# An MLP of split fp32 products: openings and down-phase loads in another order, low parts of the fourth operand sum on VectorE

## What was changed

Openings: the first two weight units of layer 0's MLP get a place of their own and are loaded during the projection; GpSimd makes their sums; the running sum of squares and the low parts of the operand sums (products 0 to 3 during the projection, product 6 after it) move from GpSimd to VectorE and are made tile by tile; operand rows lie in other places (SIDES), so that more can be made while the projection still reads its own; the mean of squares is made in one piece of 1024 columns and one of 64, after the third and the sixth product. Passage and down phase: the hidden rows of block 0 and the down weights are loaded through ScalarE's queue; the last combinations of hidden rows, their parts and stores are made during the first turns of the down phase. Layer 1 has the same edits in its projection (VectorE's are shown; in GpSimd's the low parts and running sums are removed and the weight sums added, in ScalarE's the high parts are reordered in the same way).

```diff
--- before.py
+++ after.py
@@ -2220,6 +2220,11 @@
 U_END = U_MLP[1] + 2 * UPS + DOWNS
 
 
+def load_count(u):
+
+    return 16 * (u // 2 + 1 - (u > U_MLP[0] + 1))
+
+
 W_REC = KD
 W_REC_OUT = W_REC + 2 * KD
 R_OUT = 0
...
@@ -2251,11 +2256,12 @@
 REC_HG = AREA
 REC_CV = AREA + KD * TOK
 TAIL = NPROD * SIDE
-AT_TB, AT_S3, AT_C21, AT_C12, AT_U, AT_C11, AT_C22 = TAIL, TAIL + 544, TAIL + 1088, TAIL + 1636, TAIL + 2180, TAIL + 2728, TAIL + 3272
+AT_TB, AT_C12, AT_C21, AT_S3, AT_U, AT_C11, AT_C22 = TAIL, TAIL + 544, TAIL + 1088, TAIL + 1636, TAIL + 2180, TAIL + 2728, TAIL + 3272
 AT_S4 = AT_TB
 AT_SQ, AT_SSUM = TAIL + 544, TAIL + 1636
 AT_RSTD = TAIL + 3816
 AT_PART = AT_C11
+AT_RAW0, AT_RAW1 = TAIL + 2800, TAIL + 3824
 AT_LAST_ROW = TAIL + 3208
 ARENA = AT_LAST_ROW + ROW
 
...
@@ -2268,7 +2274,7 @@
 REC_XS = REC_RSTD + TOK
 
 
-SIDES = ((0, 1, 2, 3, 4, 5, 6), (4, 5, 6, 0, 1, 2, 3))
+SIDES = (((0, 1), (2, 3), (4, 5), (6, 7), (9, 10), (11, 12), (13, 8)), ((8, 9), (10, 11), (12, 13), (0, 7), (2, 3), (4, 5), (6, 1)))
 RING = ((0, 1, 2, 5, 6, 3, 4), (4, 5, 6, 0, 1, 2, 3))
 PART_AT = ((0, 1, 2, 3, 4, 5, 6), (1, 2, 3, 4, 0, 6, 5))
 HIDDEN_RAW = (0, 3, 4, 5, 6)
...
@@ -2514,8 +2521,13 @@
                 d.load_x(sp, i)
             for i in range(2, XPARTS):
                 d.load_x(sp, i)
-            for u in range(4, KD + 2):
+            for u in range(4, KD):
                 d.load(sp, u, u % 2, u)
+                if u == 4:
+                    for t, at in enumerate((AT_RAW0, AT_RAW1)):
+                        sp.dma_start(d.view(at, KD * P), a["w_units"][U_MLP[0] + t]).then_inc(d.first_in[t], 16)
+            for t in range(2):
+                d.load(sp, U_MLP[0] + 2 + t, t, KD + t)
 
         @block.gpsimd
         def _(pool):
...
@@ -2531,22 +2543,10 @@
             for n in range(KD):
                 if n + 2 < KD:
                     d.split_low(pool, HOME_OUT, n + 2, n % 2)
-                if 1 <= n < KD - 1:
-                    d.sum_up(pool, n, 0)
-                if n == KD - 2:
-                    for i in range(3):
-                        mlp.weight_low(pool, 0, i)
-                for i in ((1, 2) if n % 2 else (0,)):
-                    mlp.low_of(pool, i, n // 2)
-                if n == KD - 2:
-                    for i in (3, 4):
-                        mlp.weight_low(pool, 0, i)
-            for kp in range(KP):
-                mlp.low_of(pool, 3, kp)
-            for i in (5, 6):
-                mlp.weight_low(pool, 0, i)
-            for kp in range(KP):
-                mlp.low_of(pool, 6, kp)
+                for x in ((), (0, 1), (2, 3))[n] if n < 3 else ():
+                    mlp.weigh(pool, 0, x)
+                for i in {4: (0, 1), 5: (2,), 6: (3, 4), 7: (5, 6)}.get(n, ()):
+                    mlp.weight_low(pool, 0, i)
 
         @block.scalar
         def _(act):
...
@@ -2563,10 +2563,12 @@
                 nc.scalar.activation(d.out_row(k, 0)[:, 0:TS], psf[:, TS * k:TS * (k + 1)], ACT.Copy).then_inc(own_high, 1)
             act.wait_ge(d.par_in, 16)
             for n in range(KD):
+                if n == 4:
+                    for i in range(3):
+                        mlp.weight_high(act, 0, i)
                 if n == KD - 1:
-                    for i in range(5):
-                        if i == 3:
-                            act.wait_ge(d.made, n)
+                    act.wait_ge(d.made, n)
+                    for i in (3, 4):
                         mlp.weight_high(act, 0, i)
                     act.wait_ge(last_read, 2)
                     for kp in range(KP - 1):
...
@@ -2577,15 +2579,13 @@
                 act.wait_ge(d.taken[n % 2], n // 2 + 1)
                 if n % 2 == 0:
                     mlp.first_rows(act, n // 2)
-                d.square(act, n, 0)
                 for i in ((2, 3) if n % 2 else (1,)):
                     mlp.high_of(act, i, n // 2)
+                d.square(act, n, 0)
             mlp.high_of_row(act, 4, KP - 1)
             mlp.high_of_row(act, 5, KP - 1)
             for i in (5, 6):
                 mlp.weight_high(act, 0, i)
-            for kp in range(KP):
-                mlp.high_of(act, 6, kp)
 
         @block.tensor
         def _(pe):
...
@@ -2668,27 +2668,35 @@
                 if n == 0:
                     d.split_high(dve, HOME_OUT, 0, 1, 1)
                 if n == KD - 1:
-                    for x in range(4):
-                        mlp.weigh(dve, 0, x)
-                    for i in (4, 5):
-                        for kp in range(KP - 1):
-                            mlp.low_of_row(dve, i, kp)
+                    dve.wait_ge(last_read, 1)
+                    mlp.fourth(dve, KP - 2)
+                    mlp.low_of(dve, 3, KP - 2)
+                    dve.wait_ge(last_read, 3)
+                    for kp in range(KP - 1):
+                        mlp.low_of_row(dve, 4, kp)
                 dve.wait_ge(d.made, n + 1)
                 nc.vector.tensor_tensor(d.x[:, n, :, :], d.x[:, n, :, :], ps[n % 2][:, :, 0:CH], ALU.add
                                         ).then_inc(d.taken[n % 2], 1)
                 if 0 < n < KD - 2:
                     d.split_high(dve, HOME_OUT, n % 2, (n + 2) // 2, n + 1)
                 dve.wait_ge(d.taken[n % 2], n // 2 + 1)
+                kp = n // 2
                 if n % 2 == 0:
-                    mlp.first(dve, n // 2)
+                    mlp.first(dve, kp)
+                    mlp.low_of(dve, 0, kp)
                 else:
-                    mlp.second(dve, n // 2)
-                    mlp.third(dve, n // 2)
+                    mlp.second(dve, kp)
+                    mlp.third(dve, kp)
+                    mlp.low_of(dve, 1, kp)
+                    mlp.low_of(dve, 2, kp)
+                    if kp != KP - 2:
+                        mlp.fourth(dve, kp)
+                        mlp.low_of(dve, 3, kp)
+                if n:
+                    d.sum_up(dve, n, 0)
+            mlp.low_of_row(dve, 4, KP - 1)
             for kp in range(KP):
-                mlp.fourth(dve, kp)
-            d.sum_up(dve, KD - 1, 0)
-            for i in (4, 5):
-                mlp.low_of_row(dve, i, KP - 1)
+                mlp.low_of_row(dve, 5, kp)
         return mlp
 
 
...
@@ -2794,12 +2807,12 @@
         dve.wait_ge(self.diff[3], self.tiles + kp + 1)
         self.from_row(6, kp, 0, self.side_row(3, kp)).then_inc(self.diff[4], 1)
 
-    def low_of(self, pool, i, kp):
-        pool.wait_ge(self.hi_made[i], self.tiles + kp + 1)
+    def low_of(self, eng, i, kp):
+        eng.wait_ge(self.hi_made[i], self.tiles + kp + 1)
         if i in (0, 1, 3):
-            pool.wait_ge(self.diff[{0: 1, 1: 3, 3: 4}[i]], self.tiles + kp + 1)
-        self.nc.gpsimd.tensor_tensor(self.side(i, 1, kp), self.side_row(i, kp), self.side(i, 0, kp).bitcast(F32),
-                                     ALU.subtract).then_inc(self.lo_made[i], 1)
+            eng.wait_ge(self.diff[{0: 1, 1: 3, 3: 4}[i]], self.tiles + kp + 1)
+        eng.tensor_tensor(self.side(i, 1, kp), self.side_row(i, kp), self.side(i, 0, kp).bitcast(F32),
+                          ALU.subtract).then_inc(self.lo_made[i], 1)
 
     def ring(self, i, e):
         at = WCOLS * RING[self.layer][i] + KP * P * e
...
@@ -2808,52 +2821,59 @@
...
+    def up_raw(self, n, t):
+
+        if n or self.layer:
+            return self.d.raw[:, t, :]
+        return self.d.view((AT_RAW0, AT_RAW1)[t], KD * P)
+
+    def up_source(self, n, i):
         h = KP * P
-        raw = self.d.raw
-        return (raw[:, 0, 0:h], raw[:, 0, h:], self.wsum(0, h), self.wsum(1, h), raw[:, 1, 0:h], self.wsum(2, h), raw[:, 1, h:])[i]
-
-    def loads(self, n):
-
-        return 16 * ((self.first_unit + 2 * n) // 2 + 1)
-
-    def weigh(self, dve, n, x):
-        nc, d = self.nc, self.d
-        a11, a21, s0, s1, a12, s2, a22 = (self.up_source(i) for i in range(NPROD))
+        raw = [self.up_raw(n, t) for t in range(2)]
+        return (raw[0][:, 0:h], raw[0][:, h:], self.wsum(0, h), self.wsum(1, h), raw[1][:, 0:h], self.wsum(2, h), raw[1][:, h:])[i]
+
+    def wait_raw(self, eng, n, t):
+        if n or self.layer:
+            eng.wait_ge(self.d.w_in[t], load_count(self.first_unit + 2 * n + t))
+        else:
+            eng.wait_ge(self.d.first_in[t], 16)
+
...
...
@@ -2977,52 +3002,35 @@
             store(n, "s4", (m.combined, 4 * n + 4))
             store(n, "s2_low", (m.s_low, 2 * n + 2))
 
-        def load_hidden(b, i):
-            parts = {1: ("s1_high", "s1_low"), 2: ("s2_high", "s2_low")}.get(i) or [x for x in KINDS if m.where[x][0] == i]
-            for x in parts:
-                sp.wait_ge(m.stored[x], 16 * (m.pairs + 2 * b + 2))
-            for x in parts:
-                e = m.where[x][1]
-                sp.dma_start(m.hidden_row(b, i, e).bitcast(F32), m.hidden[b, i, e].rearrange("p q n -> p (q n)")
-                             ).then_inc(m.h_in[b % 2][i], 16)
-
         def load_even(n):
             sp.wait_ge(m.w_lo, NPROD * (n - 1) + 2)
```

(211 more changed lines are left out.)

82 lines of the change are left out of this document (34 added, 48 removed).

## The computation

```python
def sq_relu_mlp(xn, w1, w2):
    h = jax.nn.relu(jnp.einsum('btd,df->btf', xn, w1))
    return jnp.einsum('btf,fd->btd', h * h, w2)
...
    for layer in range(DEPTH):
...
        xp = xp + sq_relu_mlp(rmsnorm(xp, norm_mlp[layer]), mlp_w1[layer], mlp_w2[layer])
        xs = xs + sq_relu_mlp(rmsnorm(xs, norm_mlp[layer]), mlp_w1[layer], mlp_w2[layer])
```

## Where the time went without the edit

| | us |
|---|---|
| median of three runs | 2631.69 |
| lowest and highest | 2629.42, 2631.89 |
| the profiled execution | 2634.41 |
| its span | 2632.6 |
| PE busy in the span | 2457.1 (93%) |
| DVE busy | 1775.4 (67%) |
| POOL busy | 1419.6 (54%) |
| ACT busy | 1256.9 (48%) |

### One profiled run, no edit

One profiled execution on the slowest core, in us unless ns is written; L12 is line 12 of the kernel. 1 busy time (PEld: TensorE's weight loads), 2 busy tenths in 40 slices (PEclk: granted clock), 3 DMA queues, 4 the chain that ended last, 5 costly groups with the idle time before them and its releaser, 6 DMA issues.

```text
span 2632.6 us, 46713 instructions
## 1 busy us (share of the span) xinstructions
PE 2457.1 (93%) x17446; PEld 2276.8 (86%) x17446; DVE 1775.4 (67%) x2942; ACT 1256.9 (48%) x2318; POOL 1419.6 (54%) x948
## 2 busy tenths in 40 slices
PE   7999999989878899996999989998979999799999
PEld 6668788856668899996999989997969999799999
DVE  5368775446557777776787776656477777577877
ACT  5348884866434455553333343345345555333322
POOL 4114550027348666655777773233666666577775
PEclk9989999989888999998999999999989999999999
DMA  5402332635451455555535312133124555635352
GB/s 150 139 21 74 98 92 92 216 86 151 144 198 40 133 166 177 179 176 208 209 119 208 125 33 90 69 127 127 43 77 166 170 182 176 241 137 210 131 196 101
DMA packets 171515, 360.57 MB, mean 137 GB/s; under 512 B 29621, under 2 KB 69685, under 8 KB 171013
## 3 DMA queue, kind: packets, MB, share of 16 engines
q1 hardware_dynamic: 166810, 352.31, 39.4%
q10 hardware_dynamic: 4480, 5.27, 0.6%
HBM read 251.19 MB, written 127.38 MB: 144 GB/s over the span
## 4 chain that ended last, share of the span: by engine, by line
PE 59%; DVE 4%; POOL 3%; issue 2%; DMA 2%; ACT 2%; SPq 1%; DVEq 0%; ACTq 0%; POOLq 0%
PE d_ps L3282 24%; PE d_ps L3234 23%; PE d_ps L2404 11%; DMA unit_raw<-w_units 1%; PE d_ps L3634 1%; POOL row_parts L2801 1%; POOL plain_tail L2431 1%; POOL row_parts L2937 1%; DVE row_parts L2770 1%; DMA row_parts<-hidden_parts 0%; SPq L2965 0%; SPq L2986 0%; DVE row_parts L3762 0%; DVE weight_rows L2837 0%; POOL plain_tail L3041 0%
## 5 line engine op out<-in xcount | busy, mean ns | idle before, releaser
L3282 PE MATMUL d_ps<-row_parts,weight_parts 128*128 128x272 f32 x5376 | 686.8, 291 | 40.0 <-DVE x_t L3390 29.7
L3234 PE MATMUL d_ps<-row_parts,weight_parts 128*128 128x272 f32 x5376 | 686.0, 291 | 40.2 <-POOL row_parts L2801 22.9
L3282 PEld LDWEIGHTS d_ps<-row_parts,weight_parts 128*128 128x128 f32 x5376 | 683.8, 191 | 42.9 <-issue 38.0
L3234 PEld LDWEIGHTS d_ps<-row_parts,weight_parts 128*128 128x128 f32 x5376 | 683.7, 191 | 42.1 <-issue 32.7
L3390 DVE TENSOR_TENSOR x_t<-x_t,d_ps 128x544 f32<-128x544 f32 (+1 forms) x512 | 394.6, 786 | 131.0 <-PE d_ps L3282 125.8
L2404 PE MATMUL d_ps<-row_parts,weight_parts 128*128 128x364 f32 (+1 forms) x1944 | 338.7, 335 | 28.6 <-DVE row_parts L2626 12.0
L2404 PEld LDWEIGHTS d_ps<-row_parts,weight_parts 128*128 128x128 f32 x1944 | 330.1, 191 | 34.3 <-issue 19.6
L2856 POOL TENSOR_TENSOR weight_parts<-unit_raw,weight_parts 128x512 fp32r<-128x512 f32 x128 | 169.9, 1328 | 235.2 <-ACT weight_parts L2852 235.2
L2922 ACT ACTIVATE weight_parts<-unit_raw 128x512 fp32r<-128x512 f32 x128 | 80.2, 627 | 410.3 <-DVE unit_raw L2902 393.4
L2926 POOL TENSOR_TENSOR weight_parts<-unit_raw,weight_parts 128x512 fp32r<-128x512 f32 x128 | 176.5, 1379 | 158.8 <-ACT weight_parts L2922 155.0
L2937 POOL TENSOR_TENSOR row_parts<-row_parts 128x1088 fp32r<-128x1088 f32 x80 | 203.3, 2558 | 22.0 <-ACT row_parts L2932 21.9
(11 more groups left out here) (400 smaller groups left out, 3997.4 us busy)
## 6 DMA issues: line engine op xcount, KB each, us to landing
unit_raw<-w_units SPq DMA_DIRECT2D x160, 512.0 KB, 4.2
row_parts<-hidden_parts SPq DMA_DIRECT2D x144, 544.0 KB, 8.3
hidden_parts<-plain_tail SPq DMA_DIRECT2D x224, 272.0 KB, 4.8
hidden_parts<-own_rows SPq DMA_DIRECT2D x64, 272.0 KB, 4.8
unit_raw<-w_in SPq DMA_DIRECT2D x48, 256.0 KB, 2.8
proj_rows<-rows SPq DMA_DIRECT2D x32, 256.0 KB, 2.0
s_win<-win_cache SPq DMA_DIRECT2D x2, 3968.0 KB
proj_rows<-rows SPq DMA_DIRECT2D x36, 128.0 KB, 1.8
```

The source lines that it names most:

```text
L3234: last = nc.tensor.matmul(out[:, c, :], m.ring(i, e)[:, P * kp:P * (kp + 1)], m.side(i, f, kp)[:, HC * c:HC * (c + 1)], start=(i in (0, 1, ...
L3282: last = nc.tensor.matmul(out[:, c, :], m.part_slot(g, i, e)[:, P * q:P * (q + 1)], m.hidden_row(b, i, f)[:, at:at + HC], start=(i in (0, ...
```

## Forecast, written ahead of the run

TensorE was taken to bound the dense part, so only its idle time counts: openings 13 and 14 us, passages 16 each, 59 in all, less 5 for ScalarE, giving 2578 us, range 2560 to 2600.

## On the chip

New time over old: 0.9865, so faster.

Four runs of the changed kernel had a median of 2595.82 us (2594.2 to 2602.24), against 2631.79 us before (2629.42 to 2637.0): a ratio of 0.9865, 95% interval 0.9843 to 0.9887, so 36 us faster. The profiled execution took 2595.46 us, its span is 2593.6 us.

What follows compares the result with a forecast made beforehand.

Steps and rivals of the forecast that it cites:

- the waits would mostly go: Passages from up to down: waits of 5.49 and 9.08 us should mostly go, with one or two small ones.
- the longer wait: Passage: 9.08 us of TensorE's waiting, put down to a weight load that took 12.44 us in the one queue.
- 16 us: Forecast saving in each passage from up to down products, 32 us for two.
- 13 were forecast: First opening of an MLP: some 24 us in place of 36.9, so 13 us saved.
- products one to four would follow almost at once: First opening: with low parts, running sum of squares and weight sums spread over the projection, these products hardly wait.
- VectorE falling behind in the projections: Strongest way to the other side: eight odd turns over by 8 us each, 64 in all, about 2640 us; slower 0.04.
- The wait for the mean: First opening: product five waits about 5 us, since VectorE makes the operand's last low parts ahead of the mean.
- the reciprocal: First opening: its greater length costs another 5 us ahead of product seven.
- These terms: First opening: product times, about 5 us for the mean and 5 for the reciprocal, given as some 24 us.
- 14 were forecast: Second opening: 14 us saved, where one wait of 18.84 us for GpSimd's low parts stood.
- VectorE's four low parts: Opening: four operations of 0.7 us ahead of the mean, given as the reason product five waits about 5 us.
- 5 us for ScalarE: Taken off the summed gain, without a stated place, since ScalarE now issues loads and may be late.

## Looking back

### Why the direction was right and the size too large

The forecast was 2578 us in a range of 2560 to 2600; the kernel took 2595.82 us. The gain was 36 us, where 54 were forecast. The chances, 0.93 for faster and 0.03 for the same, fit this badly: with 2 per cent as the line between the two, the measured 1.35 per cent counts as "the same", and so does half of the stated range, from 2579 us up.

**Main cause.** The change took time out of four stretches in which TensorE stood still. The larger part is the two passages from up to down products: 42.4 to 30.2 us and 41.8 to 30.4 us. The passage's part of the change, put alone into the kernel before, gave 23 us (2610.33 against 2633.32, ratio 0.9908, interval 0.9888 to 0.9927). The openings, with their projections, gave 5.6 and 11.0 us by the traces. Against this stand 6.5 us lost between layer 0's down products and the end of the recurrence's first 63 products. The other stretches differ by at most 0.7 us each: over 250 us of down products and 245 us of up products TensorE was busy without a gap in both traces.

**Passages: right that the waits would mostly go, wrong why, and 4 us too much for each.** The prediction put the longer wait, 9.08 us for a weight load that took 12.44 us, on its place in the one queue behind the hidden rows. With all down weights back in SyncE's queue, behind those rows, the passages took 30.2 and 30.3 us, as in the changed kernel. SyncE had been held, before the change, by the stores of the last hidden parts, which GpSimd finished at 1213.6 us, 22.7 us after the last up product; moved behind, they hold nothing up. In the first passage TensorE's waits fell from 19.8 to 9.4 us, and the 144 products took 20.7 us in place of 22.6. How the rest of the gain divides between the moved combinations and block 0's loads by ScalarE was not separated.

What made it 12 and not 16 us is a wait that the change brings in. ScalarE starts eight loads of 544 KB between its last copies, and a store of 272 KB, which the next copy waits for since it frees the place, took 12.8 us beside them, where such a store takes 4.8 us in the median. The copy waited 10.2 us for it and TensorE 8.6 us behind the copy. With the loads after the copy TensorE's first wait was 2.6 us and the passages took 26.0 and 25.7 us. The Trainium skill's page "DMA: Bandwidth & Descriptors", section "Queues, rings and completion order", says that the queues of ScalarE and SyncE are rings on the same 16 DMA engines, and that each engine takes turns between the queues it has work for, so that transfers of one can be expected to slow those of the other. The trace agrees, by the 12.8 us.

**First opening: 5.6 us where 13 were forecast.** The step that failed is that products one to four would follow almost at once. Product one did; product two waited 7.6 us, since VectorE began the last addition to x 6.8 us after the projection's last product (829.65 against 822.81 us). The prediction had named this danger, VectorE falling behind in the projections, at 8 us in each odd turn and with TensorE held up by it. VectorE did work almost without a pause, but in the middle turns it stayed about 4 us behind, which the projection hardly felt (54.3 to 54.8 us), and only its lateness at the end cost time. Before the change the last addition had been later still, 10.0 us (837.57 against 827.58), and GpSimd's low parts and the mean came behind it in the chain that TensorE waited for. The wait for the mean was 3.7 us where about 5 were forecast; the second piece of the mean cost 1.7 us ahead of product seven, where 5 were forecast for the reciprocal. (These terms add up to 22.8 us, which the prediction rounded up to 24.) From the projection's last product to the fifth product it took 27.7 us in place of 36.9; of these 9.1 us about 3 were lost again in the following products, 1.7 of them to the second piece of the mean, and 0.5 in the projection.

**Second opening: 11.0 us where 14 were forecast.** The 18.84 us wait for GpSimd's low parts went, as forecast. The last addition was 3.7 us late there, and 4.4 us of wait before the second product and 3.6 for the mean remained.

**The place of the fourth sum's low parts: the sign was wrong.** The prediction charged VectorE's four low parts to the wait for the mean. With them on GpSimd that wait grew, from 3.7 to 5.3 us and from 3.6 to 6.4, as VectorE's other operations took up to 2.7 times as long beside them. And with the sum of squares of the first projection given back to GpSimd, which frees VectorE of six additions, the first opening was 3.5 us longer, not shorter; there GpSimd's weights came late as well and stalled the projection. So the stretching, seen before the change as 771 against 1797 ns and named in the prediction only as a danger, and not the number of operations, decides where the low parts belong. The Trainium skill's page "SBUF — State Buffer", section "Who interferes with whom", says that a VectorE instruction with two SBUF inputs contends with a GpSimd instruction that reads SBUF. These runs agree: a pair of subtractions with both inputs in SBUF took 5.67 us beside GpSimd's operations and 1.36 us alone.

**The seam to the recurrence: left out of the sum.** The prediction took off 5 us for ScalarE, which now issues loads and may be late, without a place. The place was here: ScalarE waited 5.2 us, for GpSimd's last low part, to issue the last weight load, and the high rows of the recurrence's input stood behind that wait. The stretch from layer 0's down products to the recurrence's first 63 products grew from 36.0 to 41.0 us, and these products took 1.5 us longer. But only 2.7 us of this belong to ScalarE's wait, since two kernels with the same wait took 38.7 us here. The rest came with an operation of VectorE's on 8 elements that took 3.85 us in place of 0.97 beside GpSimd's work, in three of the five traces with that wait. With only the last two loads given back to SyncE the stretch was 36.0 us again, the 63 products took 10.74 us, and the kernel took 2588.95 us in one run. That the term of 5 us comes so near to the 6.5 found is in part luck.

Summed by its terms: 27 us forecast for the openings and 16.6 found, 32 for the passages and 23.6 found, 5 taken off and 6.5 lost at and right behind the seam.

### What to carry to other kernels

A transfer's wait is often the wait of what stands before it in its queue: before adding a queue, look at what its issuer stood at, and move stores whose data come late behind loads that are due. An engine that issues loads in its own order also inherits their waits, so give it only loads whose conditions are met by then; the down weights on ScalarE gained about 4 us inside the down phases, and the last of them lost most of it again. Work moved between VectorE and GpSimd is to be priced beside the other's work, not alone: a shorter list on VectorE made it later here, twice.

### What the runs showed of the hardware

- An operation of VectorE's that moves 1024 elements of a partition (a cast, 0.68 us alone) took 2.91 us beside GpSimd, and 544-element subtractions with both inputs in SBUF about 2.8 us in place of 0.7: a quarter of the speed.
- An operation of VectorE's on 8 elements of a partition took 3.85 us in three traces and 0.97 us in the others, beside the same three operations of GpSimd's (an addition of 1092 elements and two fills). In the changed kernel it began at 1554.55 us and ended at 1558.40, when GpSimd's third operation ended (1558.38 us).
- A store of 272 KB took 12.8 us beside eight loads of 544 KB from another queue, against 4.8 us in the median.
